# Attention of two passes beside down products only, and seven block products for four more thirds

## The diff under test

Four thirds, (1,0,1), (1,0,2), (1,1,1) and (1,1,2), join `WINO`. They are the thirds beside which the attention of passes 0 and 2 runs. In these two passes the attention is now spread over the steps of the down products alone: 9 pairs of heads in the first third, 7 in the second, with three empty slots after the ninth pair, so that nothing of the attention is under way while the second third's block products run. The scores of these passes use banks 0 and 1 in place of 4 and 5, and the sums of inputs lie in parts of `K`, `V`, `xn` and `act` that are free then. The weight sums of (1,0,1) and (1,0,2) are made by VectorE and read while they are in the ring; those of (1,1,1) and (1,1,2) are loaded.

```diff
-WINO = tuple((n, 0, T) for n in (2, 3) for T in range(3)) + ((1, 1, 0), (2, 1, 0)) + tuple(
-    (NPASS - 1, 1, T) for T in range(3))
+WINO = ((1, 0, 1), (1, 0, 2)) + tuple((n, 0, T) for n in (2, 3) for T in range(3)) + tuple(
+    (1, 1, T) for T in range(3)) + ((2, 1, 0),) + tuple((NPASS - 1, 1, T) for T in range(3))
+
+DOWN_ONLY = (0, 2)
...
-BESIDE = [x for n in range(NPASS) for x in WINDOWS[n]]
+BESIDE = [x for n in range(NPASS) if n not in DOWN_ONLY for x in WINDOWS[n]]
+DRAINED = [x for n in DOWN_ONLY for x in WINDOWS[n]]
...
+def down_steps(n, w, T):
+
+    nch = nch_of(T)
+    first = 4 if (n, w, T) in WINO else 0
+    steps = [(d, c) for d in range(first) for c in range(nch - 1)]
+    steps += [(d, nch - 1) for d in range(first)]
+    return steps + [(d, c) for d in range(first, 16) for c in range(nch)]
...
+PAIRS_BY_THIRD = ((9, 7), None, (9, 7))
+
+
+def pass_fills(n):
+
+    fs = [f for f, x in enumerate(FILLS) if x["n"] == n]
+    if n not in DOWN_ONLY:
+        return fs
+    cut = LAST_FILL[n * 16 + PAIRS_BY_THIRD[n][0] - 1] + 1
+    return [f for f in fs if f < cut] + [None] * 3 + [f for f in fs if f >= cut]
...
+            products += [1] * (16 * nch) if n in DOWN_ONLY else [8] * (4 * nch) + [nch] * 16
...
-    S_BANKS = (4, 5)
+    S_PAIR = [0 if n in DOWN_ONLY else 2 for n in range(NPASS)]
...
     # pe, ffn: one beat of attention after each down matmul
+                if drained:
+                    attend(att, beat)
+                    beat += 1
...
     # act, wino: before the block products of these thirds
+            elif (n, w, T) in DRAINED and T == 1:
+                act.wait_ge(s_qk, 2 * w * 26 + 26)
+            elif (n, w, T) in DRAINED:
+                g = pairs_before(n, w, T)
+                act.wait_ge(s_y, g)
+                act.wait_ge(s_rs, FILLS[LAST_FILL[g - 1]]["rs"])
...
     # act, ffn: before the attention of these thirds
+            if (n, w, T) in DRAINED:
+                act.wait_ge(s_act, ffn_at(n, w) * 44 + c1 * 2)
...
+        def make_T_aside(n, w, j):
+
+            x, t = xn[n % 2], ASIDE_FFNS.index((n, w))
+            B11, B12, B21, B22 = (x[:, 4 * k:4 * k + 4, slab(s)] for k in range(2) for s in range(2))
+            if j == 0:
+                if w == 0:
+                    dve.wait_ge(s_gu, plain_before(n, w, 1) * 2)
+                else:
+                    dve.wait_ge(s_dn, hd_at(n, w, 0, 7, 1))
+                dve.tensor_tensor(out=asideK[:, 0:4, :], in0=B12, in1=B11, op=ALU.subtract).then_inc(s_Ta0, 1)
+                dve.tensor_tensor(out=asideV[:, 0:4, :], in0=B22, in1=B12, op=ALU.subtract).then_inc(s_Ta2, 1)
+            if j == 1:
+                dve.wait_ge(s_Ta0, t + 1)
+                dve.wait_ge(s_Ta2, t + 1)
+                dve.tensor_tensor(out=B12, in0=B22, in1=asideK[:, 0:4, :], op=ALU.subtract).then_inc(s_Ta1, 1)
...
     # dve, wino: weight sums beside the block products
+            if (n, w, T) in MAKES:
+                make_sums(n, w, c0 + 1, 0)
+                make_sums(n, w, c0 + 1, 1)
...
                     second_gate(late)
+                    if (n, w, T) in MAKES and late + 2 < nch_of(T):
+                        make_sums(n, w, c0 + late + 2, 0)
+                        make_sums(n, w, c0 + late + 2, 1)
```

More of the change, by code:

```diff
@@ L185 @@
 WINO_FFNS = [x for x in FFNS if (x[0], x[1], 0) in WINO]
+ASIDE_FFNS = [x for x in FFNS if (x[0], x[1], 1) in DRAINED]
 def share(j, beats, total):
@@ L264, in made, with read_when_made @@
     return FIRST[U] and STREAM[U][1] == "s"
+def read_when_made(U):
+    n, kind, w, c = STREAM[U]
+    return (n, w, [T for T in range(3) if THIRDS[T][0] <= c < THIRDS[T][1]][0]) in WINO
 def made_until(U):
@@ L343, with beats_of @@
 FILLS, LAST_FILL = attention_fills()
-PASS_FILLS = [[f for f, x in enumerate(FILLS) if x["n"] == n] for n in range(NPASS)]
-def beats_of(T):
-    return (THIRDS[T][1] - THIRDS[T][0]) * 4 + 16
+PAIRS_BY_THIRD = ((9, 7), None, (9, 7))
[5 more added lines that the diff above has]
+    return [f for f in fs if f < cut] + [None] * 3 + [f for f in fs if f >= cut]
+PASS_FILLS = [pass_fills(n) for n in range(NPASS)]
+def beats_of(n, T):
+    return nch_of(T) * 16 if n in DOWN_ONLY else nch_of(T) * 4 + 16
 def attention_slots(n):
@@ L358, in attention_slots @@
     for k, f in enumerate(fs):
[L359 to L371, removed]
+        if f is not None:
+            sums[k + (3 if FILLS[f]["i"] % 2 == 0 and not FILLS[f]["last"] else 2)].append(f)
+    parts = [(len(sums), WINDOWS[n])]
+    if n in DOWN_ONLY:
+        first = fs.index(None) + 3
+        parts = [(first, WINDOWS[n][:1]), (len(sums) - first, WINDOWS[n][1:])]
+    beats, begun = [], 0
+    for slots, thirds in parts:
+        products = []
+        for _, _, T in thirds:
+            nch = nch_of(T)
+            products += [1] * (16 * nch) if n in DOWN_ONLY else [8] * (4 * nch) + [nch] * 16
+        done, k = 0, 0
+        for x in products:
+            done += x
+            own = []
+            while k < slots and (k + 1) * sum(products) <= done * slots:
+                own.append(begun + k)
+                k += 1
+            beats.append(own)
+        begun += slots
     return beats, sums
@@ L378, in first_beat, with pairs_before @@
 def first_beat(n, w, T):
-    own = [x for x in WINDOWS.values() if (n, w, T) in x][0]
-    return sum(beats_of(x[2]) for x in own[:own.index((n, w, T))])
+    a, own = [(a, x) for a, x in WINDOWS.items() if (n, w, T) in x][0]
+    return sum(beats_of(a, x[2]) for x in own[:own.index((n, w, T))])
+def pairs_before(n, w, T):
+    a = [a for a in DOWN_ONLY if (n, w, T) in WINDOWS[a]][0]
+    return a * 16 + (PAIRS_BY_THIRD[a][0] if WINDOWS[a].index((n, w, T)) else 0)
 def build_nc():
@@ L435, in build_nc @@
     ps = [pair[i // 2][:, i % 2, :] for i in range(8)]
-    S_BANKS = (4, 5)
+    S_PAIR = [0 if n in DOWN_ONLY else 2 for n in range(NPASS)]
     O_BANK, D_BANK = 6, 7
+    asideK = K[:, :, 1024:1536]
+    asideV = V[:, 8:12, :, :].rearrange("p a b c -> p (a b c)").rearrange("p (k t) -> p k t", k=5)
     def sem(name):
@@ L485, in build_nc @@
     s_T = sem("T")
+    s_Ta0 = sem("Ta0")
+    s_Ta1 = sem("Ta1")
+    s_Ta2 = sem("Ta2")
+    s_Ta3 = sem("Ta3")
     s_wp = sem("wp")
@@ L511, in build_nc, with T_of @@
     s_plh = sem("plh")
+    def T_of(n, w, T, j, k):
+        if (n, w, T) not in DRAINED:
+            return T_all[:, j, k, :]
+        if j == 0:
+            return asideK[:, k, :]
+        if j == 1:
+            return xn[n % 2][:, k, slab(1)]
+        if j == 2:
+            return asideV[:, k, :]
+        return (asideK[:, 4, :], asideV[:, 4, :], act_b[:, 14, :], act_b[:, 15, :])[k]
     def ffn_at(n, w):
@@ L601, in wait_slot @@
             eng.wait_ge(s_made, made_until(source_of_made(V)) * 4)
-        if not made(V):
+        if not made(V) or read_when_made(V):
             eng.wait_ge(*freed(V))
@@ L700, in attend @@
             for k in SLOTS[n][0][beat]:
-                if 1 <= k <= len(fs):
+                if 1 <= k <= len(fs) and fs[k - 1] is not None:
                     row_sums(fs[k - 1])
@@ L721, in ffn @@
             early = EARLY.get((n, w, T))
+            if (n, w, T) in DRAINED:
+                pool.wait_ge(s_act, ffn_at(n, w) * 44 + c1 * 2)
+                for d, c in down_steps(n, w, T):
+                    if c == 0 and d % 4 == 0:
+                        ahead(n, "dn", w, T, d // 4)
+                    attend(att, beat)
+                    beat += 1
+                    if c == c1 - c0 - 1:
+                        if early and 4 <= d < 12:
+                            add_square(early[0], early[1], d - 4)
+                return
             for mp in range(4):
@@ L839, in ffn @@
             banks = down_banks(n, w, T)
-            ahead = 4 if (n, w, T) in WINO else 0
-            for d, (m, s) in enumerate(down_order(n, w, T)[:ahead]):
+            drained = (n, w, T) in DRAINED
+            for d, c in down_steps(n, w, T):
+                m, s = down_order(n, w, T)[d]
                 r = unit(n, "dn", w, T, m // 2)[:, 0:2 * nch * 128].rearrange(
                     "p (a c n) -> p a c n", a=2, c=nch)
[L844 to L863, removed]
+                if c == 0:
+                    take(banks[d % 4], s_hd, hd_at(n, w, T, m, s))
+                if m == 0:
+                    pe.wait_ge(s_act, group_at(n, w, c0 + c, s))
+                mm = pe.matmul(ps[banks[d % 4]], lhsT=r[:, m % 2, c, :], rhs=act_b[:, 2 * c + s, :],
+                               start=(c == 0), stop=(c == nch - 1),
+                               skip_group_check=((n, w, T) in WINO))
+                if c == nch - 1:
+                    mm.then_inc(s_dn, 1)
+                if drained:
+                    attend(att, beat)
+                    beat += 1
+                if c < nch - 1:
+                    continue
+                if att is not None and not drained:
                     attend(att, beat)
@@ L873, in wino @@
```

(86 more changed lines are left out.)

## The program it belongs to

```python
def swiglu_ffn(x, w_gu, w_down):
    g, u = jnp.split(x @ w_gu, 2, axis=-1)
    return (jax.nn.silu(g) * u) @ w_down

h = h + 0.5 * swiglu_ffn(rms_norm(h, ffn1_norm[i]), ffn1_w_gu[i], ffn1_w_down[i])
u = rms_norm(h, mix_norm[i])
qa, ka, va, qb, kb, vb = jnp.split(u @ w_in[i], split_points, axis=-1)
# ya: 8 heads of 64, own chunk of 64 and 8 previous chunks, learned bias
# yb: 8 query heads, 2 key/value heads, window 128, ALiBi, sinks
ga, gb = jnp.split(jax.nn.sigmoid(u @ w_gate[i]), 2, axis=-1)
h = h + (ga * (ya @ w_proj_a[i]) + gb * (yb @ w_proj_b[i])) @ w_out[i]
h = h + 0.5 * swiglu_ffn(rms_norm(h, ffn2_norm[i]), ffn2_w_gu[i], ffn2_w_down[i])
ple_gate = jax.nn.sigmoid(rms_norm(h, ple_norm[i]) @ w_ple_gate[i])
h = h + ple_gate * (p[i] @ w_ple_proj[i])
```

## Where the time went without the edit

| | before |
|---|---|
| time, median of 3 runs (lowest to highest) | 2875.94 us (2874.99 to 2876.5) |
| profiled execution: its own time | 2876.6 us |
| profiled execution: span of the slowest core | 2875.6 us |
| TensorE matmul busy | 2817.0 us (98%), 14332 matmuls |
| VectorE / ScalarE / GpSimd busy | 1569.7 / 1311.6 / 504.0 us |
| share of TensorE in the chain that ended last | 88% |
| granted TensorE clock, core by core | 0.997 to 0.998 |
| DMA, mean over the span | 127 GB/s |

### Its profile

One profiled execution on the slowest core, in us unless ns is written; L12 is line 12 of the kernel. 1 busy time (PEld: TensorE's weight loads), 2 busy tenths in 40 slices (PEclk: granted clock), 3 DMA queues, 4 the chain that ended last, 5 costly groups with the idle time before them and its releaser, 6 DMA issues.

```text
span 2875.6 us, 49720 instructions; the slowest of 8 cores (2870.0 to 2875.6 us)
## 1 busy us (share of the span) xinstructions
PE 2817.0 (98%) x14332; PEld 1266.8 (44%) x14332; DVE 1569.7 (55%) x2589; ACT 1311.6 (46%) x2092; POOL 504.0 (18%) x479
## 2 busy tenths in 40 slices
PE   6999999999999999999999999999999999999998
PEld 2444454444444444444445444444444444444443
DVE  3446646654566656665563545566555355546455
ACT  3122366643766562343346664343335667433223
POOL 0012200332031331220020032221011123220001
PEclk9999999999999999999999999999999999999999
DMA  8973733365286667344442112634443221225442
GB/s 200 226 168 106 176 101 117 113 145 132 60 211 136 168 165 194 122 142 133 154 130 76 60 66 63 202 111 132 140 147 96 73 66 57 70 88 171 137 142 101
DMA packets 101485, 366.58 MB, mean 127 GB/s; under 512 B 11760, under 2 KB 11760, under 8 KB 100976
## 3 DMA queue, kind: packets, MB, share of 16 engines
q1 hardware_dynamic: 79360, 284.22, 30.2%
q0 software_dynamic: 21872, 79.18, 14.5%
HBM read 325.61 MB, written 91.75 MB: 145 GB/s over the span
## 4 chain that ended last, share of the span: by engine, by line
PE 88%; ACT 5%; issue 3%; DVE 1%; DMA 1%; POOL 0%; ACTq 0%; DVEq 0%; SPq 0%; POOLq 0%
PE ps L830 23%; PE ps L860 19%; PE ps L1033 7%; PE ps L1056 4%; PE ps L1072 3%; PE ps L1041 3%; PE ps L919 2%; PE ps L924 2%; PE ps L893 2%; PE ps L900 2%; PE ps L912 2%; PE ps L975 2%; PE ps L907 2%; PE ps L886 2%; PE ps L961 2%
## 5 line engine op out<-in xcount | busy, mean ns | idle before, releaser
L830 PE MATMUL ps<-sb_xn,sb_ring 128*128 128x512 bf16 x3008 | 682.7, 382 | 12.9 <-DMA sb_ring<-w 7.9
L860 PE MATMUL ps<-sb_act,sb_ring 128*128 128x512 bf16 x2532 | 566.6, 379 | 2.1 <-DVE sb_h L1521 2.1
L830 PEld LDWEIGHTS ps<-sb_xn,sb_ring 128*128 128x128 bf16 x3008 | 283.3, 98 | 369.6 <-issue 50.9
L1521 DVE SCALAR_TENSOR_TENSOR sb_h<-ps,sb_h 128x512 f32<-128x512 f32 x384 | 261.9, 689 | 271.9 <-PE ps L860 270.9
L860 PEld LDWEIGHTS ps<-sb_act,sb_ring 128*128 128x128 bf16 x2532 | 241.0, 98 | 299.0 <-issue 17.2
L675 POOL TENSOR_TENSOR sb_rstd<-sb_rstd,sb_P 128x512 f32<-128x512 f32 x144 | 188.9, 1322 | 670.3 <-ACT sb_P L1127 667.9
L1305 ACT ACTIVATE sb_P<-ps 128x1024 bf16<-128x1024 f32 (+1 forms) x208 | 207.4, 997 | 216.8 <-PE ps L975 209.9
L1033 PE MATMUL ps<-sb_xn,sb_ring 128*128 128x512 bf16 x1024 | 231.4, 379 | 0.0
L1364 DVE SCALAR_TENSOR_TENSOR sb_xn<-sb_h,sb_gains,sb_rstd 128x512 bf16<-128x512 f32 x256 | 183.3, 744 | 27.1 <-ACT sb_rstd L1140 27.1
L949 PE MATMUL ps<-sb_xn,sb_ring 128*128 128x512 bf16 x832 | 195.9, 379 | 0.0
L1602 DVE SCALAR_TENSOR_TENSOR sb_tt<-sb_th,ps 128x512 f32<-128x512 f32 x128 | 87.6, 687 | 156.2 <-PE ps L1041 131.0
(11 more groups left out here) (116 smaller groups left out, 3837.1 us busy)
## 6 DMA issues: line engine op xcount, KB each, us to landing
sb_ring<-wb SPq DMA_DIRECT2D x379, 512.0 KB, 3.8
wb<-sb_ring SPq DMA_DIRECT2D x143, 512.0 KB, 5.9
sb_ring<-w POOLq DMA_DIRECT2D x99, 512.0 KB, 9.0
out<-sb_h POOLq DMA_DIRECT2D x24, 512.0 KB, 3.4
sb_h<-x SPq DMA_DIRECT2D x16, 512.0 KB, 11.8
sb_h<-x POOLq DMA_DIRECT2D x16, 512.0 KB, 7.6
out<-sb_h POOLq DMA_DIRECT2D x16, 256.0 KB, 2.3
sb_ring<-p POOLq DMA_DIRECT2D x4, 512.0 KB, 5.7
```

The costliest lines, as they stand in the source:

```text
L830: mm = pe.matmul(b, lhsT=r[:, e, k, :], rhs=xn[n % 2][:, k, slab(s)], start=(k == 0), stop=(k == 7))
L860: mm = pe.matmul(b, lhsT=r[:, m % 2, c, :], rhs=act_b[:, 2 * c + s, :], start=(c == 0), stop=(c == nch - 1), skip_group_check=(d < ahead))
L1521: dve.scalar_tensor_tensor(out=h[n % 2][:, m, slab(s)], in0=ps[banks[d % 4]], scalar=0.25 if plain else 0.5, in1=h[n % 2][:, m, slab(s)], ...
```

## Timing with the edit

Run time went up by 1.8%.

The kernel got slower. It took 2928.11 and 2929.91 us, against 2874.99 to 2876.5 us before: 1.0184 times (95% interval 1.0163 to 1.0206).

What follows compares the result with a forecast made beforehand. The prediction took TensorE to bound the kernel where the change acts. 24.3 us saved less 23 us of waits (12, 8 and 3) left nearly nothing; with some waits partly hidden it forecast 2872 us, range 2860 to 2890 us.

Steps and rivals of the forecast that it cites:

- 23 us of new waits: In the changed attention and block products: estimated uncovered waits of 12, 8 and 3 us, set against 24.3 us saved.
- TensorE bounds the kernel there: Attention stretches of passes 0 and 2: TensorE busy 40.00 of 40 us, so only its instructions and new waits count.
- The block products save 112 matmuls, 24.3 us: Four thirds, seven chunks each: gate/up products fall from 32 to 28 per chunk, at 0.217 us each.
- A slot of 1.74 us "just covers" the loop of 1.7 us: Attention beside down products: 0.87 us down products plus 0.87 us attention per slot cover the 1.7 us score-bank loop.
- About 3 us at the start of each third, 12 in all: Third starts: ScalarE awaits the last gated value, loads a table, takes the first exponential; three slots lack weighted products.
- Denominators, squares and row sums together, 4 us per pass, 8 in all: Attention: pair logarithm and reciprocal between exponentials, next norm's squares, GpSimd row sums up to 2.12 us; 8 us uncovered.
- Block products wait for the last outputs and another table, 1.5 us, twice: After the first drained third, block products wait for last outputs and a table load: 3 us in all.
- The other side: Score loop doesn't fit most slots as VectorE carries other work: 14 us more, about 2887 us; slower had chance 0.32.

## Afterwards

### Why the prediction was wrong

The forecast was 2872 us, a small gain, from 24.3 us saved and 23 us of new waits; the kernel took 2928 to 2930 us.

**The main cause.** The attention of two passes, which had 13.2 products of 512 columns under each slot of its schedule (672 over 51 slots), got 4.1 (224 over 54). Those don't cover what ScalarE, VectorE and GpSimd do behind a fill (the scores, exponential, factors and weighted products of a slot). The four stretches of down products that now carry the attention hold 178.2 us of matmuls and last 246.1 us, 67.9 us too long. Moving the attention alone, with plain gate/up products, took 2940.75 us, 64 us more than before. Issuing the down matmuls of these stretches twice, 8.3 per slot, added 97 us of work and only 36 us of time, and left 5.8 of the 67.9 us.

Point by point:

- *TensorE bounds the kernel there, so only its instructions count, and new waits:* right. It was busy 185.85 of 186.1 us before.
- *The block products save 112 matmuls, 24.3 us:* the count is right (14332 to 14220). Net they gave 12 us, the difference between the kernel with the attention moved alone and the changed one; block-product stretches of 169.8 us of work lasted 178.1 us, partly at half clock and by 2.3 us in one wait for weights from DMA.
- *A slot of 1.74 us "just covers" the loop of 1.7 us from scores to exponential to scores:* this step failed. It compared two averages through one pair of banks and took 0.04 us of slack for cover, so that whatever else stands on ScalarE, VectorE or GpSimd goes straight to TensorE. A slot lasted 2.28 us on average (246.1 us over 108). The scores waited 20.9 us, 7.5 of them in the four first pauses and 13.4 later; in 9.4 of these ScalarE had made the reciprocal (0.63 us) of a pair just before the exponential, which the prediction had in a term of its own.
- *About 3 us at the start of each third, 12 in all:* right in kind, high in size. The first exponential does wait for the last gated value and a table load of 1.28 us, and the pause on TensorE is 1.8 to 2.0 us, 7.5 us for four; what came on top was the half clock behind each of them, which the term didn't have.
- *Denominators, squares and row sums together, 4 us per pass, 8 in all:* the most mis-sized term, as 22.0 us of waits belong to it, 9.4 for denominators and 12.6 for row sums. Another 4.8 us were for VectorE's factors, some of which GpSimd's adds delayed. The row sums alone held TensorE for 12.6 us, as GpSimd works through up to 2.1 us per sum and the adds of the next norm's squares in the same queue. With row sums over 16 columns the kernel took about 20 us less, with two pairs of score banks 8 us less, with both edits 37 us less.
- *Block products wait for the last outputs and another table, 1.5 us, twice:* this wait didn't come. After the first of the two thirds TensorE had no pause over 0.2 us in the block products of either pass.
- *Nothing for the clock:* left out. In these stretches it fell to half seven times on core 5, each time just behind a pause of 1.8 to 2.5 us. Filling most pauses with idle matmuls brought the clock back to 1.00 on that core and won 4 us net; 12.7 us is the bound from 25.5 us at half clock.
- *The other side: if the loop doesn't fit, another 0.15 us for each of 96 fills, 2887 us:* right in part. With the 20 us that the prediction had listed for these stretches taken off, 47.9 us over 96 fills are 0.5 us each, three times its price. And the scores waited in 37 of 96 fills, not in most; the row sums (12.6 us) and the clock (up to 12.7 us), which this way doesn't name, took another part.

The range, 2860 to 2890 us, went wrong with that step: it took "just covered" for covered, where the trace of before had shown the same chain only with three times the products under it.

### What to carry to other kernels

Work that hides behind matmuls is priced by slack per step. Add, for one step, every link that passes through a single buffer or a single queue, with its worst neighbour and not its mean; if matmuls cover it by a few per cent, count the whole jitter as lost. Before packing such work closer, thin its cover in a copy of the kernel or double it, as here, and see how the waits answer: 13.2, 8.3 and 4.1 products per slot gave about 0, 6 and 68 us. Where several links are near the limit, shorten each alone and then all together: here 8, 20 and 37 us, so no single link was the cause.

### What the runs showed of the hardware

**GpSimd's adds hold up VectorE's bf16 operations.** In the changed kernel's two attention stretches of pass 0 (core 5), VectorE's bf16 operations with both operands in SBUF took at most 0.43 us where no GpSimd add overlapped them (mean 0.38 us, 53 of them). The 19 that overlapped one took 0.95 us on average, up to 2.13 us. On the timeline such an operation begins 0.07 us behind a GpSimd add and ends 0.29 us after the add's end:

```profile
510.08 1.64 POOL L757 TENSOR_TENSOR sb_tt<-sb_tt,sb_P 128x768 f32<-128x768 f32 x1
...
510.15 1.86 DVE L1533 TENSOR_TENSOR sb_ring<-sb_ring 128x512 bf16<-128x512 bf16 x1
...
513.39 0.41 PE L1072 MATMUL ps<-sb_P,sb_V 128*64 128x384 bf16 x4 [1.92 <-DVE sb_P L1713]
```

L1533 makes weight sums, and TensorE's 1.92 us are for a factor that VectorE does after it and an update of h. The Trainium skill, "SBUF — State Buffer", section "SBUF: two separate sides", says that the port pair shared by VectorE and GpSimd is an exclusive lock held for a whole instruction; the durations above agree.

**A pause of about 2 us in an otherwise busy TensorE can halve its clock just afterwards.** On core 5 of the changed kernel the first attention stretch starts at 458.1 us at 1.00; a pause of 1.90 us ends at 462.36 us, and from 463.5 us the clock is 0.5 for 3.4 us. Of the ten pauses of 1.8 us or more in the four stretches seven had such a fall behind them, and three, of 2.41 to 2.55 us, had none. With idle matmuls in most pauses no fall was left there (one on each other core), and with each down matmul issued twice, where no pause was over 1.1 us, none came on core 2. The Trainium skill, "TensorE: Matmul & The Clock Gate", section "HAM oscillation — how this bites in real kernels", describes waits for DMA of about 3 to 5 us between groups of matmuls, each of which brings the engine back to its lower clock. This trace agrees on the fall, but here shorter pauses, of 1.8 to 2.5 us, were enough in seven cases of ten.
